# Expert pairs of a mixture of experts: half rows on 128 partitions, row numbers kept on chip, and the wide block's down product in high and low parts

**Profiler page.** The page is one execution under the profiler, slowest core; times in us unless marked ns, Lnnn a source line. Parts: engine busy times, 40 slices in busy tenths (PEclk is TensorE's granted clock), DMA queues, the critical chain, the costliest instruction groups (busy, mean ns, idle before and its releaser), DMA issues. The chain is left out here.

```text
span 3065.8 us, 36696 instructions
## 1 busy us (share of the span) xinstructions
PE 2790.0 (91%) x13914; PEld 1870.6 (61%) x13914; DVE 1269.5 (41%) x1949; ACT 638.7 (21%) x1046; POOL 230.3 (8%) x242
## 2 busy tenths in 40 slices
PE   4999996987797899999997898898879899999998
PEld 2888784765576555445543687787658654455444
DVE  3666365896525211111113755572545411111113
ACT  4222322652302000000002521243122100000002
POOL 0000000000000100000002121121000001000002
PEclk6999997999998899999998999899889899999999
DMA  6642375688626799999996414443661799999995
GB/s 247 250 162 79 100 266 165 214 254 320 218 98 264 276 404 410 411 413 407 411 411 210 117 55 105 83 119 116 234 221 49 273 402 411 412 407 410 410 410 213
DMA packets 294059, 800.04 MB, mean 261 GB/s; under 512 B 38300, under 2 KB 160729, under 8 KB 233921
## 3 DMA queue, kind: packets, MB, share of 16 engines
q1 hardware_dynamic: 249488, 694.08, 61.1%
q10 hardware_dynamic: 29328, 58.60, 5.2%
q0 software_dynamic: 15136, 45.91, 4.3%
HBM read 684.79 MB, written 113.72 MB: 260 GB/s over the span
## 5 line engine op out<-in xcount | busy, mean ns | idle before, releaser
L1211 PE MATMUL m_ps_y<-m_wa,m_hTa 128*128 128x512 f32 x560 | 255.5, 599 | 0.0
L1190 PE MATMUL m_ps_ga<-m_wa,m_xTa 128*128 128x512 f32 x560 | 253.6, 606 | 1.4 <-issue 1.4
L1200 PE MATMUL m_ps_b<-m_wb,m_xTb 128*64 128x256 f32 x2240 | 249.5, 381 | 0.0
L1190 PE MATMUL m_ps_ua<-m_wa,m_xTa 128*128 128x512 f32 x560 | 246.0, 592 | 0.0
L1747 PE MATMUL xp_acc<-xp_xh,xp_wh 128*128 128x512 f32 (+3 forms) x600 | 223.3, 372 | 6.3 <-DVE xp_xl L2030 6.3
L1749 PE MATMUL xp_acc<-xp_xh,xp_wl 128*128 128x512 f32 (+3 forms) x600 | 220.9, 368 | 0.0
L1748 PE MATMUL xp_acc<-xp_xl,xp_wh 128*128 128x512 f32 (+3 forms) x600 | 220.9, 368 | 0.0
L1200 PEld LDWEIGHTS m_ps_b<-m_wb,m_xTb 128*64 128x64 f32 x2240 | 157.8, 137 | 102.3 <-issue 26.5
L1313 DVE TENSOR_TENSOR m_hida<-m_ps_ua,m_sila 128x512 f32<-128x512 f32 x35 | 24.2, 692 | 471.9 <-PE m_ps_ua L1190 471.9
L1281 ACT ACT_TABLE_LOAD x35 | 44.9, 1283 | 752.9 <-PE m_ps_ga L1190 672.2
L2926 PE MATMUL xq_acc<-xq_xh,xq_wh 128*128 128x512 f32 x448 | 181.3, 405 | 13.6 <-PEq L2995 6.4
(11 more groups left out here) (703 smaller groups left out, 4464.8 us busy)
## 6 DMA issues: line engine op xcount, KB each, us to landing
m_wa<-in_w_dram SPq DMA_DIRECT2D x102, 1024.0 KB, 11.6
m_wb<-in_w_dram SPq DMA_DIRECT2D x102, 1024.0 KB, 11.3
m_wa<-in_w_eg_dram SPq DMA_DIRECT2D x36, 1024.0 KB, 13.4
m_wa<-in_w_eu_dram SPq DMA_DIRECT2D x36, 1024.0 KB, 12.0
m_wb<-in_w_eg_dram SPq DMA_DIRECT2D x36, 1024.0 KB, 10.7
m_wb<-in_w_eu_dram SPq DMA_DIRECT2D x36, 1024.0 KB
m_wa<-in_w_ed_dram SPq DMA_DIRECT2D x36, 1024.0 KB, 14.1
m_wb<-in_w_ed_dram SPq DMA_DIRECT2D x36, 1024.0 KB, 15.7
```

What stands on the lines that cost most here:

```text
L1190: last = nc.tensor.matmul(out[:, :], xT_a[:, j, :], w[:, k, :], start=(j == 0), stop=(j == J - 1))
L1200: last = nc.tensor.matmul(ps_b[c * SB:(c + 1) * SB, p // 2, :], xT_b[:, j, :], w[:, k, c * HF:(c + 1) * HF], start=(j == 0), stop=(j == J ...
L1211: last = nc.tensor.matmul(ps_y[:, d * NF:(d + 1) * NF], hT_a[:, k, :], w[:, c, d * NF:(d + 1) * NF], start=(k == 0), stop=(k == JF - 1))
```

**Old kernel.**

- time, median of 3 runs: 3064.92 us (3062.59 to 3066.51)
- span of the profiled execution: 3065.8 us
- TensorE busy over the span: 2790.0 us (91%)
- VectorE, ScalarE, GpSimd busy: 1269.5, 638.7, 230.3 us
- moved by DMA: 800.04 MB, 261 GB/s over the span
- two expert stages: about 980 to 1570 and 2360 to 2990 us, 35 pairs in both
- stretch 1229.50 to 1265.00 us, in the first expert stage: TensorE busy 35.50, VectorE 5.91, ScalarE 2.26 us; granted clock 1.00; DMA share 1.02, 410 GB/s
- stretch 2440 to 2960 us, in the second: TensorE busy 520.00, VectorE 88.15, ScalarE 34.51 us; granted clock 1.00; DMA share 1.01, 406 GB/s

**Reference program.**

```python
    def expert_block(args):
        xb, e = args
        return (jax.nn.silu(xb @ w_eg[e]) * (xb @ w_eu[e])) @ w_ed[e]

    y_rows = lax.map(expert_block, (rows, blk_exp)).reshape(n_rows, d)
```

**Modification.** The narrow block's 64 rows are gathered as 128 half rows, so that the lower half of each row lies on partitions 0 to 63 and the upper half on 64 to 127. Four transposes of 128x128 take the place of eight of 64x128, and the narrow expert's gate and up weights are laid out to match: piece 0 holds the first half of the inner dimension, piece 1 the second. The row numbers of all pairs are kept on chip: the one-hot products give them with the row within the block on the partitions and the pair along the columns. GpSimd copies one column of them ahead of each gather. The table in DRAM, its store and the loads from it go. The wide block's down product is made of three products in f32r: high by high, high by low and low by high part. ScalarE makes the high part of the weights and VectorE the low part, and VectorE makes both parts of the transposed hidden rows. The down weights' buffers are free again once the low part is made. The same edits are in the routing of both blocks.

```diff
-        g_dram, u_dram = (w.rearrange("e (p j) f -> e p (j f)", j=J) for w in (w_gate, w_up))
+        ga_dram, ua_dram = (w.rearrange("e (p j) f -> e p (j f)", j=J) for w in (w_gate, w_up))
+        gb_dram, ub_dram = (w.rearrange("e (h p j) f -> e h p (j f)", h=2, j=J // 2) for w in (w_gate, w_up))
         d_dram = w_down.rearrange("e (h p c) d -> e h p (c d)", h=2, c=2)
 
-        def piece(e, p):
-            return (g_dram, u_dram)[p // 2][e][:, p % 2 * WF:(p % 2 + 1) * WF] if p < 4 else d_dram[e][p - 4]
+        def piece_a(e, p):
+            return (ga_dram, ua_dram)[p // 2][e][:, p % 2 * WF:(p % 2 + 1) * WF] if p < 4 else d_dram[e][p - 4]
+
+        def piece_b(e, p):
+            return (gb_dram, ub_dram)[p // 2][e][p % 2] if p < 4 else d_dram[e][p - 4]
...
                         for t in range(T):
-                            nc.tensor.matmul(ps_f[0:SB, 0:2], ol[:, k, t, :], oh[:, k, t, 0:3:2], **b[t])
-                            last = nc.tensor.matmul(ps_f[SB:P, 0:1], ol[:, k, t, :], oh[:, k, t, 1:2], **b[t])
-                        if k == 1:
-                            last.then_inc(s_ft, 1)
-                        for t in range(T):
-                            last = nc.tensor.matmul(ps_l[0:NHI, :, :].rearrange("p t n -> p (t n)")[:, 0:SB], oh[:, k, t, :], ol[:, k, t, :],
-                                                    **b[t])
-                    last.then_inc(s_table, 1)
+                            blocks = oh[:, k, t, :].rearrange("p (i c) -> p c i", c=3)
+                            nc.tensor.matmul(ps_f[0:SB, :, :], ol[:, k, t, :], blocks[:, 0:3:2, :], **b[t])
+                            last = nc.tensor.matmul(ps_f[SB:P, :, :], ol[:, k, t, :], blocks[:, 1:3, :], **b[t])
+                    last.then_inc(s_ft, 1)
...
-                    nc.vector.tensor_copy(idx_a[:, :], ps_f[:, 0:1]).then_inc(s_fi, 1)
-                    nc.vector.tensor_copy(idx_b[:, :], ps_f[0:SB, 1:2]).then_inc(s_fi, 1)
+                    nc.vector.tensor_copy(idx_a[:, :], ps_f[:, 0, :]).then_inc(s_fi, 1)
+                    nc.vector.tensor_scalar(idx_b[:, :], ps_f[:, 1, :], 2.0, upper[:, 0:1], ALU.mult, ALU.add).then_inc(s_fi, 1)
...
-        xT_a, xT_b = sb("xTa", [P, J, P]), sb("xTb", [P, J, SB])
+        xT_a, xT_b = sb("xTa", [P, J, P]), sb("xTb", [P, J // 2, P])
+        row_a, row_b = sb("rowa", [P, 1], I32), sb("rowb", [P, 1], I32)
         sil_a, sil_b = sb("sila", [P, NF]), sb("silb", [P, HF])
         hid_a, hid_b = sb("hida", [P, NF]), sb("hidb", [P, HF])
-        hT_a, hT_b = sb("hTa", [P, JF, P]), sb("hTb", [P, JF // 2, P])
+        hT_b = sb("hTb", [P, JF // 2, P])
+        hT_ah, hT_al = sb("hTah", [P, JF, P], F32R), sb("hTal", [P, JF, P], F32R)
+        wd_h, wd_l = sb("wdh", [P, 2, WF], F32R), sb("wdl", [P, 2, WF], F32R)
...
                     for p in (4, 5):
-                        sp.wait_ge(s_used, 12 * i + p + 5)
-                        sp.dma_start(w_a[p][:, :], piece(e_a, p)).then_inc(s_wa[p], 16)
+                        sp.wait_ge(s_wdl, 2 * i + p - 5)
+                        sp.dma_start(w_a[p][:, :], piece_a(e_a, p)).then_inc(s_wa[p], 16)
...
-                def gather(i, rows, idx, x, s_xt, r):
+                def gather(i, idx, row, src, x, s_xt, r):
 
                     pool.wait_ge(s_xt, i + 1)
                     pool.sem_inc(s_one, 1)
-                    pool.dma_start(idx[:, :], rows).then_inc(s_idx[r], 16)
-                    pool.wait_ge(s_idx[r], 16 * i)
+                    nc.gpsimd.tensor_copy(row[:, :], idx[:, bass.ds(i, 1)]).then_inc(s_row[r], 1)
+                    pool.wait_ge(s_row[r], i)
                     pool.sem_inc(s_one, 1)
-                    pool.indirect_dma_start(x[:, :], None, xr_dram,
-                                            bass.IndirectOffsetOnAxis(ap=idx[:, :], axis=0)).then_inc(s_xb[r], 16)
+                    pool.indirect_dma_start(x[:, :], None, src,
+                                            bass.IndirectOffsetOnAxis(ap=row[:, :], axis=0)).then_inc(s_xb[r], 16)
 
                 def gather_pair(i):
-                    gather(i, slot_v[i][0:P], idx_a, x_a, s_xta, 0)
-                    gather(i, slot_v[i][P:PAIR], idx_b, x_b, s_xtb, 1)
-
-                pool.wait_ge(s_tab, 16)
+                    gather(i, idx_a, row_a, xr_dram, x_a, s_xta, 0)
+                    gather(i, idx_b, row_b, xr_half, x_b, s_xtb, 1)
...
-                    for j in range(J):
-                        last = nc.tensor.transpose(ps_x[:, j, 0:SB], x_b[:, j::J], ident[0:SB, 0:SB])
+                    for j in range(J // 2):
+                        last = nc.tensor.transpose(ps_x[:, j, :], x_b[:, j::J // 2], ident[:, :])
...
+                    h = p % 2
                     for k in range(J // 2):
-                        j = p % 2 * J // 2 + k
                         for c in range(2):
-                            last = nc.tensor.matmul(ps_b[c * SB:(c + 1) * SB, p // 2, :], xT_b[:, j, :],
-                                                    w[:, k, c * HF:(c + 1) * HF], start=(j == 0), stop=(j == J - 1))
+                            last = nc.tensor.matmul(ps_b[c * SB:(c + 1) * SB, p // 2, :], xT_b[:, k, h * SB:(h + 1) * SB],
+                                                    w[:, k, c * HF:(c + 1) * HF], start=(h == 0 and k == 0), stop=(h == 1 and k == J // 2 - 1))
                     last.then_inc(s_used, 1)
 
                 def down_a(i, h):
 
-                    w = w_a[4 + h][:, :].rearrange("p (c d) -> p c d", d=D)
-                    pe.wait_ge(s_wa[4 + h], 16 * i + 16)
+                    w_h = wd_h[:, h, :].rearrange("p (c d) -> p c d", d=D)
+                    w_l = wd_l[:, h, :].rearrange("p (c d) -> p c d", d=D)
+                    pe.wait_ge(s_wdl, 2 * i + h + 1)
                     for c in range(2):
                         k = 2 * h + c
                         for d in range(2):
-                            last = nc.tensor.matmul(ps_y[:, d * NF:(d + 1) * NF], hT_a[:, k, :], w[:, c, d * NF:(d + 1) * NF],
-                                                    start=(k == 0), stop=(k == JF - 1))
+                            o, cols = ps_y[:, d * NF:(d + 1) * NF], slice(d * NF, (d + 1) * NF)
+                            nc.tensor.matmul(o, hT_ah[:, k, :], w_h[:, c, cols], start=(k == 0), stop=False)
+                            nc.tensor.matmul(o, hT_ah[:, k, :], w_l[:, c, cols], start=False, stop=False)
+                        if k == 0:
+                            pe.wait_ge(s_hTl, i + 1)
+                        for d in range(2):
+                            o, cols = ps_y[:, d * NF:(d + 1) * NF], slice(d * NF, (d + 1) * NF)
+                            last = nc.tensor.matmul(o, hT_al[:, k, :], w_h[:, c, cols], start=False, stop=(k == JF - 1))
...
                     nc.scalar.activation(sil_a[:, :], ps_ga[:, :], ACT.Silu).then_inc(s_sila, 1)
+                    for h in range(2):
+                        act.wait_ge(s_wa[4 + h], 16 * i + 16)
+                        nc.scalar.activation(wd_h[:, h, :], w_a[4 + h][:, :], ACT.Copy).then_inc(s_wdh, 1)
...
                     nc.vector.tensor_tensor(hid_a[:, :], ps_ua[:, :], sil_a[:, :], ALU.mult).then_inc(s_hida, 1)
+                    for h in range(2):
+                        v.wait_ge(s_wdh, 2 * i + h + 1)
+                        nc.vector.tensor_tensor(wd_l[:, h, :], w_a[4 + h][:, :], wd_h[:, h, :].bitcast(F32),
+                                                ALU.subtract).then_inc(s_wdl, 1)
                     v.wait_ge(s_hta, i + 2)
-                    nc.vector.tensor_copy(hT_a[:, :, :], ps_h[:, :, :]).then_inc(s_hTa, 1)
+                    nc.vector.tensor_copy(hT_ah[:, :, :], ps_h[:, :, :]).then_inc(s_hTa, 1)
+                    v.wait_ge(s_hTa, i + 1)
+                    nc.vector.tensor_tensor(hT_al[:, :, :], ps_h[:, :, :], hT_ah[:, :, :].bitcast(F32), ALU.subtract).then_inc(s_hTl, 1)
```

More of the change, by code:

```diff
@@ L19 @@
 TINY = 1e-37
-POOL_DMA_SEMAPHORES = 8
+POOL_DMA_SEMAPHORES = 6
 F32 = mybir.dt.float32
@@ L42, in moe_phase @@
     xr_dram = nc.dram_tensor(f"{tag}_xr", (SEQ, D), F32, kind="Internal").ap()
-    slot_tok = nc.dram_tensor(f"{tag}_slot_tok", ((NPAIR + 2) * PAIR, 1), I32, kind="Internal").ap()
     blk_dram = nc.dram_tensor(f"{tag}_blk", (1, 4 * NPAIR), I32, kind="Internal").ap()
@@ L50, in moe_phase @@
     JF = NF // P
-    s_idx, s_xb, s_ga = pool_dma[0:2], pool_dma[2:4], pool_dma[4:8]
+    s_xb, s_ga = pool_dma[0:2], pool_dma[2:6]
+    xr_half = xr_dram.rearrange("s (h d) -> (s h) d", h=2)
     with ExitStack() as ctx:
@@ L65, in moe_phase @@
         pos1, pos2 = kept("pos1", [P, T], I32), kept("pos2", [P, T], I32)
-        NHI = (NPAIR + 2) * PAIR // SB
-        tab = sb("tab", [NHI, SB], I32)
-        s_tab = sem("tab")
+        NB = NPAIR + 2
+        NHI = NB * PAIR // SB
         WF = J // 2 * NF
-        idx_a, idx_b = sb("idxa", [P, 1], I32), sb("idxb", [SB, 1], I32)
-        x_a, x_b = sb("xa", [P, D]), sb("xb", [SB, D])
```

(61 more changed lines are left out.)

11 lines of the change are left out of this document (4 added, 7 removed).

**After the run.** Change in run time: -1.7%.

The changed kernel took 3014.72 us (median of 4 runs, 3013.27 to 3018.96) against 3065.72 us for the kernel before on the same chip: a ratio of 0.9834, 95% interval 0.9820 to 0.9848, so 51 us less. The profiled execution after spans 3012.7 us, 53 us less than the one before.

What follows compares the result with a forecast made beforehand. TensorE was taken to bound the expert stages only just, with transfers also at their limit. Some 45 us saved in both stages plus 2 or 3 us from the routing's table gave 3017 us, range 2988 to 3042.

Steps and rivals of the forecast that it cites:

- 0.5 for the transposes: In each pair on TensorE, four of the eight transposes of narrow rows go: 0.5 us of 1.09 saved.
- The product's term: Wide block's down product on TensorE: two halves of 3.6 us become 24 products taking 5.5 us, 1.7 us less a pair.
- their limit at 34.6 us a pair before and 34.3 after: Transfers in the expert stages: about 34.6 us a pair; removed row-number loads free perhaps 0.3 us, leaving about 34.3.
- Some 8 pairs: In each expert stage TensorE runs ahead at 32.2 us a pair for some 8 pairs, then waits for weights.
- a lead of 16 us: Waiting room in each stage: landing time grows from 14 us to 30 us or so, saving 16 us.
- 77 us on TensorE: TensorE alone would need about 32.2 us a pair, so 35 pairs would save 77 us.
- 5 us of dropped transfers: Removed loads of row numbers in the expert stages: 5 us saved in each stage.
- The routing's table: The routing's table is dropped: 2 or 3 us saved.
- The way to a slower kernel: Splits waiting for late weights hold up VectorE's evictions and ScalarE's Silu; 1 us more a pair gives 3100 us; slower 0.06.

**Why the prediction was right.**

The forecast was 3017 us; the changed kernel took 3014.72. It rested on one picture: TensorE sets the length of a pair, the transfers are just as close to their limit, so a shorter product gains fully only until the loads, which are issued a pair ahead, have used up that lead. The runs bear the picture out. The main cause of the measured outcome is a shorter pair: TensorE needed 34.42 us before and needs 32.58 now, and it keeps that pace for 11 or 12 pairs of each stage, until the transfers hold it at 33.5 us. Taken back one at a time, the product costs 29 of the 51 us and the half rows 21. The sizes in the forecast were off, on both sides, and the errors cancelled: that the total came within 3 us is in good part luck.

- **What the change gained on TensorE.** Of the 1.84 us that a pair lost, 1.30 us are the down product in three f32r products instead of one in float32: with the float32 product put back the pair lasts 33.88 us and the kernel takes 3043.86 us. The other 0.54 us go with the half rows: with these undone the pair lasts 33.12 us while it is free of waits. Most of it, 0.43 us, is seen at the four transposes in place of eight: from their start to the next product it is 0.59 us (1252.94 to 1253.53) instead of 1.02 (1264.76 to 1265.78). The forecast had 2.2 us, with 1.7 for the product and 0.5 for the transposes. The product's term was too large: the float32 product was taken from the lengths of its rows, whose ends overlap with what follows, and the new one as 24 bare steps. From its start to the next product's start the down product, with the two small transposes within it, went from 7.29 to 5.92 us.
- **What the transfers allow.** The forecast put their limit at 34.6 us a pair before and 34.3 after, the difference for the dropped loads of row numbers. It came to 33.5. This is the term that was mis-sized most, and its cause was missed: the narrow rows' gather. Fetched as 64 whole rows onto 64 partitions, it came with a dip of the rate of all transfers in each pair, to 287 GB/s over 2 us in the one that was looked at. As 128 half rows on 128 partitions, with the same bytes, it passes at 411 GB/s. With the half rows undone the limit is 34.35 us again and the kernel takes 3035.52 us. The row numbers' loads, put back alone, make it 33.68 us, and the old order of the narrow weights leaves it at 33.5 us.
- **How long TensorE runs ahead.** Some 8 pairs were forecast, from a lead of 16 us used up by 2.1 us a pair. 11 or 12 pairs ran without a wait in each stage: the lead was 10.4 us, as the landing time of the wide down pieces grew from 18.1 to 28.5 us, but the gap between 32.58 and 33.5 us is less than half as wide as the one forecast. From there each pair waits 0.9 us. With 2 of the 12 MB left out in the second block its pairs stay at 32.59 us to the end and the kernel takes 3007.99 us, so these waits are the transfers'. They cost 10.7 us in both stages.
- **The sum.** 35 pairs at 1.84 us are 64.4 us, less the 10.7 us of waits: some 54 us, against 52.5 us that the two stages lost and 51 us in the medians. The forecast had 77 us on TensorE, of which 32 would be given back. Its own terms don't give that: 16 us of lead and 5 us of dropped transfers in each stage are 42 us in both, not 45. And the 5 us were counted from the limit of 34.6 us, while a pair had lasted 34.42; down to 34.3 us that is 0.12 us a pair, 2 us a stage. Put right in this way, the same terms give about 3026 us.
- **Where it was luck.** A limit of 34.3 us, as forecast, was measured too: with the narrow gather back on 64 partitions and all products as changed, the pairs of the first stage lasted 32.58 and later some 34.3 us. That stage took 606.4 us, 14.2 less than before, where the forecast had 21. The changed kernel's 26.3 us were reached only through the lower limit, which the forecast did not foresee.
- **The routing's table.** Its 2 or 3 us didn't come: outside the two stages the spans of before and after agree within 1 us (53.1 us less in all, 52.5 of them in the stages).
- **The way to a slower kernel.** The splits were feared to hold up VectorE and ScalarE by waiting in order for late weights. They do: the late waits of TensorE are for transposed hidden rows that stand behind the low part on VectorE. But they come only when the weights themselves are late, and without that lateness no wait is left.

Why the gather's form matters to the other transfers is only in part shown. The Trainium skill, on the page "SBUF — State Buffer" in the section on the DMA port swizzle, says that partitions 0 to 63 reach only half of the 16 ports. By that, a gather onto 64 partitions would crowd half of the ports while the weights need all of them; the dips agree in direction (287 against 411 GB/s). In the dip the DMA engines as a whole stay fully taken (share 1.04 and 1.00), so it is not that some of them had no work. No row here shows ports or engines one by one, and no run tells rows of half the size from twice the partitions; but the wide gather, with whole rows of 4 KB on 128 partitions, leaves no such dip in the slices of the kernel before, which speaks for the partitions.

**What to carry to other kernels.**

Where two limits lie close together, as 34.42 and 34.6 us did here, read the second one from how the time from issue to landing drifts: it grows when the transfers lose ground and falls when they gain it. Here a growth of 0.95 us in pairs of 32.58 us gave 33.5 us, and that is what the pairs came to. A lead of one loop turn is worth that lead once, for the whole loop, not for each turn. And look for dips in the rate over one turn before the limit is taken as given: a small gather onto half of the partitions cost 0.8 us of 34 here, on top of the 0.6 us or so that its 0.26 MB take at 422 GB/s.

**What the runs showed of the hardware.**

- At the full granted clock a 128x512 product with both operands in f32r follows the last every 0.23 us, and each comes with its own weight load. Three of them take less time, 0.69 us, than one in float32, whose two records stand 0.43 us apart (0.86 us a product). Two neighbours in f32r, of the kernel after:

```profile
1245.15 0.39 PE L1215 MATMUL m_ps_y<-m_wdl,m_hTah 128*128 128x512 f32 x1
...
1245.37 0.39 PE L1214 MATMUL m_ps_y<-m_wdh,m_hTah 128*128 128x512 f32 x1
```

- A core alone moved 422 GB/s between DRAM and SBUF for hundreds of microseconds, with its DMA share at 1.02. The Trainium skill, "DMA: Bandwidth & Descriptors", in its table of measured loads gives 425 GB/s for one of 16 MB; the trace comes near it.
- The two splits of a 1 MB piece took 1.91 us on ScalarE and 2.29 us on VectorE. In the stage with 2 of the 12 MB left out TensorE had no wait for them.
